# The end of a mixer by token tile ahead of a barrier, and a shared expert's down product moved behind the routed experts

## The diff under test

At the end of the mixer, VectorE takes the `y` items out of their banks (multiplied by the gain), while ScalarE takes the squares from the bank. The norm of `y`, the sum into `X`, the norm into `H2`, the turn into `HT` and the logits are made by token tile before the barrier, tiles 0 and 1 between the `y` products of tiles 2 and 3; only the logits of tile 3 stay behind the barrier. The shared expert's down product no longer fills the starting value of the sums, which are now both zeroed; it is made in the banks into which the last two experts' outputs are added, behind the loop, with its weights loaded there. Storing of `H2` comes ahead of the first experts' weights, and experts 3 and 2 are loaded in that order. At the end of the expert stage, VectorE alone makes the sums and the weighting that it shared with GpSimd, ScalarE makes part of the normed rows, and the turns of the first two tiles stand between the last products. Cut to its core:

```diff
         for c in range(4):
-            it.add(("y", c, tp), "act")
+            it.add(("y", c, tp), "dve")
...
+            def y_squares(c, tp):
+                item_full(act, ("y", c, tp))
+                if (c, tp) != (0, 0):
+                    act.wait_ge(s["y_squares"], 4 * tp + c)
+                for a in range(2):
+                    last = nc.scalar.activation(SQ[:, 256 * a:256 * (a + 1)], bank_of(("y", c, tp))[:, 256 * a:256 * (a + 1)], ACT.Square,
+                                                accum_out=YSUM[:, 2 * tp + a, c:c + 1])
+                last.then_inc(s["y_squares"], 1)
+
+            def y_root(tp):
                 act.wait_ge(s["y_ss"], tp + 1)
-                nc.scalar.activation(SS2[:, two], SS[:, two], ACT.Sqrt).then_inc(s["y_root"], 1)
-            for t in range(NT):
+                nc.scalar.activation(SS2[:, 2 * tp:2 * tp + 2], SS[:, 2 * tp:2 * tp + 2], ACT.Sqrt).then_inc(s["y_root"], 1)
+
+            def h2_squares(t):
                 act.wait_ge(s["mixed"], t + 1)
-                nc.scalar.activation(part(4096, D), X[:, t, :], ACT.Square, accum_out=mem["sums"][:, t:t + 1]).then_inc(
-                    s["next_sums"], 1)
-                act.wait_ge(s["next_sums"], t + 1)
+                nc.scalar.activation(SQ, X[:, t, :], ACT.Square, accum_out=XSUM[:, t:t + 1]).then_inc(s["h2_squares"], 1)
+                act.wait_ge(s["h2_squares"], t + 1)
+
+            def h2_root(t):
+                act.wait_ge(s["h2_mean"], t + 1)
+                nc.scalar.activation(XSUM[:, t:t + 1], XSUM[:, t:t + 1], ACT.Sqrt).then_inc(s["h2_root"], 1)
+
+            def turned_out(t, q, width):
+                act.wait_ge(s["ht_full"], 4 * t + q + 1)
+                lo = P * (t + 1) - width
+                nc.scalar.activation(HT[:, 2 * q:2 * q + 2, lo:lo + width], turned_rows(t, q, width), ACT.Copy).then_inc(
+                    s["ht_act"], 1)
+
+            for c in range(4):
+                y_squares(c, 0)
+            y_root(0)
+            for t in range(2):
+                h2_squares(t)
+            for t in range(2):
+                h2_root(t)
+            for c in range(3):
+                y_squares(c, 1)
+            turned_out(1, 0, 256)
+            turned_out(1, 2, 256)
+            y_squares(3, 1)
+            y_root(1)
+            h2_squares(2)
+            h2_root(2)
+            h2_squares(3)
+            h2_root(3)
+            for q in range(4):
+                turned_out(2, q, P)
+            turned_out(3, 0, P)
+            turned_out(3, 2, P)
...
+            def y_gained(c, tp):
+                dve.wait_ge(s["y_squares"], 4 * tp + c + 1)
+                gain = ROW[:, 0:1, 256 * c:256 * (c + 1)].to_broadcast([P, 2, 256])
+                v.tensor_tensor(Y[:, 2 * tp:2 * tp + 2, 256 * c:256 * (c + 1)], grid(bank_of(("y", c, tp))[:, :], 2), gain,
+                                ALU.mult).then_inc(s_dve, 1)
+
+            def y_mean(tp):
                 two = slice(2 * tp, 2 * tp + 2)
-                dve.wait_ge(s["y_sums"], 2 * tp + 2)
+                link(v.tensor_reduce(SS[:, two], YSUM[:, two, :], AX, ALU.add))
                 mark(v.tensor_scalar(SS[:, two], SS[:, two], 1.0 / D, EPS, ALU.mult, ALU.add), "y_ss", tp + 1)
+
+            def y_inverse(tp):
+                two = slice(2 * tp, 2 * tp + 2)
                 dve.wait_ge(s["y_root"], tp + 1)
                 link(v.reciprocal(SS2[:, two], SS2[:, two]))
-                for t in range(2 * tp, 2 * tp + 2):
-                    link(v.scalar_tensor_tensor(out=Y[:, t, :], in0=Y[:, t, :], scalar=SS2[:, t:t + 1],
-                                                in1=ROW[:, 0, :], op0=ALU.mult, op1=ALU.mult))
-                    mark(v.tensor_tensor(X[:, t, :], X[:, t, :], Y[:, t, :], ALU.add), "mixed", t + 1)
+
+            def mixed(t):
+                mark(v.scalar_tensor_tensor(out=X[:, t, :], in0=Y[:, t, :], scalar=SS2[:, t:t + 1], in1=X[:, t, :],
+                                            op0=ALU.mult, op1=ALU.add), "mixed", t + 1)
+
+            def h2_gained(t):
+                link(v.tensor_tensor(H2[:, t, :], X[:, t, :], ROW[:, 2, :], ALU.mult))
+
+            def h2_mean(t):
+                dve.wait_ge(s["h2_squares"], t + 1)
+                mark(v.tensor_scalar(XSUM[:, t:t + 1], XSUM[:, t:t + 1], 1.0 / D, EPS, ALU.mult, ALU.add), "h2_mean", t + 1)
+
+            def h2_rows(t):
+                dve.wait_ge(s["h2_root"], t + 1)
+                link(v.reciprocal(XSUM[:, t:t + 1], XSUM[:, t:t + 1]))
+                v.scalar_tensor_tensor(out=H2[:, t, :], in0=H2[:, t, :], scalar=XSUM[:, t:t + 1], in1=ROW[:, 1, :],
+                                       op0=ALU.mult, op1=ALU.add).then_inc(s["h2_ready"], 1)
+
+            def turned_out(t, q, width):
+                dve.wait_ge(s["ht_full"], 4 * t + q + 1)
+                lo = P * (t + 1) - width
+                v.tensor_copy(HT[:, 2 * q:2 * q + 2, lo:lo + width], turned_rows(t, q, width)).then_inc(s["ht_dve"], 1)
+
+            for c in range(4):
+                y_gained(c, 0)
+            y_mean(0)
+            y_inverse(0)
+            for t in range(2):
+                mixed(t)
+                h2_gained(t)
+            for t in range(2):
+                h2_mean(t)
+                h2_rows(t)
+            for c in range(3):
+                y_gained(c, 1)
+            turned_out(1, 1, 256)
+            turned_out(1, 3, 256)
+            dve.wait_ge(s["y_squares"], 8)
+            y_mean(1)
+            y_gained(3, 1)
+            y_inverse(1)
+            mixed(2)
+            h2_gained(2)
+            h2_mean(2)
+            mixed(3)
+            h2_rows(2)
+            h2_mean(3)
+            h2_gained(3)
+            h2_rows(3)
+            turned_out(3, 1, P)
+            turned_out(3, 3, P)
...
+            def turn_rows(t):
+                pe.wait_ge(s["h2_ready"], t + 1)
+                for k in range(KD):
+                    last = nc.tensor.transpose(turned_rows(t, k // 2, P)[:, k % 2, :], H2[:, t, k * P:(k + 1) * P], ident)
+                    if k % 2:
+                        last.then_inc(s["ht_full"], 1)
+
+            def logits(t):
+                for k in range(KD):
+                    mm(LOGITS[:, NE * t:NE * (t + 1)], HT[:, k, t * P:(t + 1) * P], WR[:, k, :], start=(k == 0),
+                       stop=(k == KD - 1))
+
             for tp in range(2):
                 for c in range(4):
                     tokens(("y", c), ("y", c, tp), tp, (yTH, yTL), "y_rest" if (c, tp) == (0, 0) else None)
-
-
-def moe(nc, sem, banks, mem, dram, s_unit, s_feed, stream, experts, rows, w_router, hand, then):
+                    if (c, tp) == (2, 1):
+                        turn_rows(0)
+                        turn_rows(1)
+            pe.wait_ge(s["wr_in"], 16)
+            pe.wait_ge(s["ht_act"], 2)
+            pe.wait_ge(s["ht_dve"], 2)
+            pe.wait_ge(*item_read(("y", 0, 1)))
+            for t in range(2):
+                logits(t)
+            turn_rows(2)
+            pe.wait_ge(s["ht_act"], 6)
+            logits(2)
+            turn_rows(3)
...
-            for n in LOADU:
+            for n in LOADU[0:2]:
                 sp.dma_start(mem["ring"][:, (n % RING) * UNIT:(n % RING + 1) * UNIT], stream[n]).then_inc(
                     s_unit[(n - U_MIX) % RING], 16)
-            for e in range(2):
-                sp.dma_start(guslot[e], experts[e, :, 0:GU]).then_inc(s_gu[e], 16)
-                sp.dma_start(dnslot[e], experts[e, :, GU:]).then_inc(s_dn[e], 16)
             for t in range(NT):
-                sp.wait_ge(s["h2_ready"], t + 1)
                 sp.dma_start(dram["xn"][t * P:(t + 1) * P, :], H2[:, t, :]).then_inc(s["h2_stored"], 16)
+            sp.dma_start(guslot[0], experts[0, :, 0:GU]).then_inc(s_gu[0], 16)
+            sp.dma_start(dnslot[0], experts[0, :, GU:]).then_inc(s_dn[0], 16)
+            sp.wait_ge(s["h2_stored"], 16 * NT)
+            sp.dma_start(guslot[1], experts[1, :, 0:GU]).then_inc(s_gu[1], 16)
+            sp.dma_start(dnslot[1], experts[1, :, GU:]).then_inc(s_dn[1], 16)
             sp.wait_ge(s["zero_ready"], 1)
-            for t in range(NT):
-                sp.dma_start(dram["sums"][1][t * P:(t + 1) * P, :], ZERO).then_inc(s["acc_stored"], 16)
-
-            for t in range(NT):
-                sp.wait_ge(s["f_copied"], 2 * t + 2)
-                sp.dma_start(dram["sums"][0][t * P:(t + 1) * P, :], F[:, t, :]).then_inc(s["acc_stored"], 16)
-            for e in (2, 3):
+            for k in range(2):
+                for t in range(NT):
+                    sp.dma_start(dram["sums"][k][t * P:(t + 1) * P, :], ZERO).then_inc(s["acc_stored"], 16)
+            for e in (3, 2):
+                if e == 2:
+                    sp.wait_ge(s["sh_full"], 4)
                 sp.dma_start(guslot[e], experts[e, :, 0:GU]).then_inc(s_gu[e], 16)
...
+            sp.wait_ge(s["gu_begun"], NE)
```

(155 more changed lines are left out.)

105 lines of the change are left out of this document (41 added, 64 removed).

## The program it belongs to

```
x   = x + gt1 * rms_norm(y @ w_out_result, g_post_mix)      # y is 512 x 1024
h2  = rms_norm(x, g_pre_ffn) * (1 + sc2) + sh2
scores = sigmoid(h2 @ w_router)                             # 64 experts, 8 chosen per token, in groups
f   = sum over chosen experts of weight * swiglu(h2[tokens], w_gu[e], w_down[e])
f   = f + swiglu(h2, w_sh_gu, w_sh_down)                    # the shared expert, width 256
x   = x + gt2 * rms_norm(f, g_post_ffn)
# second block: xn = rms_norm(x, gain); xn @ w_in, and so on
```

## Baseline

| | before |
|---|---|
| time, median of 3 runs | 2286.69 us (2284.7 to 2287.03) |
| time of the profiled execution | 2283.5 us |
| span of the profiled execution | 2281.8 us |
| TensorE (PE) busy | 2112.3 us, 93% |
| VectorE (DVE) busy | 1217.4 us, 53% |
| ScalarE (ACT) busy | 960.1 us, 42% |
| GpSimd (POOL) busy | 246.4 us, 11% |
| mean DMA rate | 172 GB/s |

### Profiler output for the unedited kernel

The page is one execution under the profiler, slowest core; times in us unless marked ns, Lnnn a source line. Parts: engine busy times, 40 slices in busy tenths (PEclk is TensorE's granted clock), DMA queues, the critical chain, the costliest instruction groups (busy, mean ns, idle before and its releaser), DMA issues.

```text
span 2281.8 us, 32594 instructions
## 1 busy us (share of the span) xinstructions
PE 2112.3 (93%) x12066; PEld 1702.8 (75%) x12067; DVE 1217.4 (53%) x2081; ACT 960.1 (42%) x1323; POOL 246.4 (11%) x221
## 2 busy tenths in 40 slices
PE   7999988995899879999988996998899999999998
PEld 4888877885477547766655764987887888899898
DVE  4858576354476536666664665437463344433433
ACT  4347464232166436665553653433432233412322
POOL 0003031000122212222221222000000000000000
PEclk9999989997999899999998998999999999999999
DMA  9821111244388739999995995211122223222221
GB/s 351 288 78 57 60 53 56 93 194 185 147 298 327 289 111 324 333 345 336 334 341 186 344 331 210 105 56 56 38 75 74 92 75 120 92 93 93 93 93 56
DMA packets 76656, 392.39 MB, mean 172 GB/s; under 512 B 16321, under 2 KB 32833, under 8 KB 46049
## 3 DMA queue, kind: packets, MB, share of 16 engines
q1 hardware_dynamic: 57506, 357.33, 41.7%
q0 software_dynamic: 19008, 33.22, 5.9%
HBM read 384.03 MB, written 42.48 MB: 187 GB/s over the span
## 4 chain that ended last, share of the span: by engine, by line
PE 56%; DMA 11%; DVE 4%; issue 2%; ACT 2%; ACTq 0%; POOL 0%; POOLq 0%; DVEq 0%; SPq 0%
PE bank L3067 16%; DMA ffn_sums<-moe_work 9%; PE bank L2070 6%; PE bank L2046 3%; PE bank L2050 3%; PE bank L2049 3%; PE bank L2744 3%; PE bank L2746 3%; PE bank L2745 3%; PE bank L2730 2%; PE bank L2731 2%; PE bank L2729 2%; DMA HT<-h_rows,adarow 2%; PE bank L2034 1%; PE bank L2004 1%
## 5 line engine op out<-in xcount | busy, mean ns | idle before, releaser
L2366 DVE TENSOR_TENSOR b_w_rest<-ring,b_w_high 128x2048 fp32r<-128x2048 f32 x63 | 144.4, 2292 | 183.3 <-ACT b_w_high L2361 183.0
L2070 PE MATMUL bank<-moe_work 128*128 128x512 f32 x512 | 235.2, 602 | 0.0
L2046 PE MATMUL bank<-moe_gu_high,moe_x_high 128*128 128x512 f32 x512 | 209.6, 409 | 13.8 <-issue 7.0
L1825 DVE TENSOR_TENSOR moe_gu_rest<-moe_work,moe_gu_high 128x2048 fp32r<-128x2048 f32 x64 | 143.8, 2288 | 126.1 <-ACT moe_gu_high L1593 126.0
L1825 DVE TENSOR_TENSOR moe_gu_rest<-ring,moe_gu_high 128x2048 fp32r<-128x2048 f32 x64 | 143.8, 2288 | 115.9 <-ACT moe_gu_high L1593 115.9
L2050 PE MATMUL bank<-moe_gu_high,moe_x_rest 128*128 128x512 f32 x512 | 203.5, 397 | 0.0
L2049 PE MATMUL bank<-moe_gu_rest,moe_x_high 128*128 128x512 f32 x512 | 203.0, 396 | 0.0
L2361 ACT ACTIVATE b_w_high<-ring 128x2048 fp32r<-128x2048 f32 x63 | 120.4, 1910 | 176.3 <-PE bank L3067 126.8
L2745 PE MATMUL bank<-b_w_rest,b_h_high 128*128 128x256 f32 x608 | 173.6, 285 | 0.0
L1614 ACT ACTIVATE moe_work<-bank,moe_work 128x512 f32<-128x512 f32 x124 | 78.5, 684 | 202.1 <-PE bank L2070 115.9
L2744 PE MATMUL bank<-b_w_high,b_h_high 128*128 128x256 f32 x544 | 159.1, 292 | 2.6 <-DVE b_h_rest L2396 2.4
(11 more groups left out here) (494 smaller groups left out, 5041.2 us busy)
## 6 DMA issues: line engine op xcount, KB each, us to landing
ring<-in_stream_dram SPq DMA_DIRECT2D x106, 1024.0 KB, 4.9
moe_work<-in_experts_dram SPq DMA_DIRECT2D x32, 2048.0 KB
moe_work<-in_experts_dram SPq DMA_DIRECT2D x64, 1024.0 KB
ring<-in_experts_dram SPq DMA_DIRECT2D x32, 2048.0 KB
X<-in_stream_dram SPq DMA_DIRECT2D x16, 512.0 KB, 7.9
mixer_work<-in_stream_dram SPq DMA_DIRECT2D x16, 512.0 KB, 6.6
X<-in_x_dram SPq DMA_DIRECT2D x8, 512.0 KB, 9.2
moe_work<-ffn_sums SPq DMA_DIRECT2D x8, 512.0 KB, 7.6
```

The lines of the kernel that those rows point to most:

```text
L1825: v.tensor_tensor(WL[o % 4][h], guslot[o % 4][:, HALF * h:HALF * (h + 1)], WH[o % 2][h], ALU.subtract).then_inc(s["w_rest"], 1)
L2046: first = mm(banks[2][:, :], xh[:, k, :], wh[h][:, c], start=(k == 0), stop=False)
L2070: last = mm(banks[bank + j][:, :], HDT[o % 2][:, k, :], w[:, k, 512 * j:512 * (j + 1)], start=(k == 0), stop=(k == 1))
L2366: nc.vector.tensor_tensor(WL[u % FEED], raw(u), high_at(u), ALU.subtract).then_inc(s["w_rest"], 1)
```

## Forecast, written ahead of the run

TensorE was taken as the engine that must not stop, its idle time and the awkwardly placed down product as the loss. Gains of 14 + 18 + 2 = 34 us gave 2253 us, range 2243 to 2264.

## On the chip

The edit saved 1.2% of the run time.

| | before | after |
|---|---|---|
| time, median (lowest to highest) | 2285.69 us (2282.88 to 2287.03), 4 runs | 2257.19 us (2255.79 to 2259.55), 4 runs |
| ratio, 95% interval | | 0.9881 (0.9867 to 0.9896) |
| span of the profiled execution | 2281.8 us | 2255.2 us |
| TensorE busy | 2112.3 us, 93% | 2112.0 us, 94% |
| VectorE busy | 1217.4 us | 1217.3 us |

What follows compares the result with a forecast made beforehand.

Steps and rivals of the forecast that it cites:

- the three steps: Gains forecast at the first shared product (14 us), from there to the first expert (18 us) and at the end (2 us).
- the step to the first shared product: Mixer's end: norming tiles 0 and 1 under products brings the first shared product from 568.3 to near 554 us, 14 us.
- The stretch to the first expert: Last index search to first expert product: 15.7 us down product becomes some 4 us of small steps; 18 us counted.
- The loop: Expert loop: itself unchanged, should only shift; no gain counted.
- The end: Behind the experts: moved products fill idle time; second block starts 4 us earlier, its second pair 2 us; 2 us gained.
- The strongest way to a slower time: Gather and weights queue behind stores, front gains only 10 us; down product adds 15 us at end: 2292 us; slower 0.03.

## Looking back

### Why the prediction was right, and which of its terms were mis-sized

**The main cause.** The kernel is 28.5 us faster (2285.69 to 2257.19 us) because TensorE's idle time was filled or taken away in front of the experts and behind them. The larger part is the shared down product: 15.7 us of products stood in front of all experts, and, now 14.4 us, they fill the time in which TensorE waits behind the last expert. With the product put back in front, together with its copies, its store and VectorE's old order around them, the kernel took 2274.97 us, 17.8 us more. With the products left out altogether at the end it took 2256.38 us, no different from 2257.19. They are free there and were not free in front. The other large part is the norming of token tiles 0 and 1 under the last products of the mixer: with those two tiles normed late the kernel took 2270.61 us, 13.4 us more.

The two prices add to 31.2 us, a little above the whole gain; the 95% interval of each of these runs is about 4 us to either side. They are not shares of the gain either: the changed kernel also gives 2.2 us back in the shared stage and waits 4.0 us for its first gather. The rest of the change at the end had no run of its own. It is seen in the run with the product put back: from the last expert product to the second block it took 22.3 us, where the kernel before, with the same products there, took 29.0; how much of these 6.7 us is kept to the end is not shown.

**The range and the sum.** The forecast was 34 us of gain, 2253 us, with a range of 2243 to 2264 us; the time is in the range, 4.2 us above the forecast. Each of the three steps that was said to gain gained, and the loop kept its length. In size, the step to the first shared product was off most, and one term was missing. By the trace the sum is 9.4 - 2.2 + 16.4 + 0 + 3.0 = 26.6 us, in the order in which the points follow, which is the difference between the two spans.

**The first shared product, said to come 14 us earlier.** It came 9.4 us earlier in the trace, and 11.0 us earlier when counted from the first `y` product. The step had two parts. The first was about 3 us of turns between the products and about 16 us behind them, up to the barrier. The second went from the barrier to the first shared product; with the last `y` product's end at 530.4 us in the kernel before and the shared product put near 554, some 4.6 us were left for it. The first part came out right in sum (19.5 in place of 19 us) by luck, as two errors cancel: the turns delayed the last product by 1.7 us only, and 17.8 us passed behind it, since TensorE also makes tile 2's logits there (3.7 us) before it turns tile 3. The second part was mis-sized: it took 7.4 us, because the shared weights needed 7.0 us to land. TensorE waited 3.6 us for them after its logits. With these loads issued ahead of the barrier the time fell to 2252.92 us.

**The shared stage, taken as unchanged.** It was not in the sum and grew by 2.2 us (32.3 to 34.5 us, from its first product's start to its last product's end). Its first 16 products took 16.1 us in place of 13.8, since TensorE came to them from a half idle stretch, with a granted clock of 0.50 and then 0.87 in place of 1.00. Filling time ahead of an engine also takes away the work that had kept its clock up.

**The stretch to the first expert, said to shrink by 18 us.** From the last shared product to the first expert product it went from 23.8 to 7.4 us, 16.4 us less. The step said that the gather of the first expert's rows would meet other traffic and took 1 to 2 us for it; the gather took 10.45 us and made TensorE wait 4.0 us. With the 2 MB of expert 3's weights held until the gather had landed, the gather took 6.35 us, TensorE did not wait, and the time was 2253.06 us. With the shared weights loaded ahead of the barrier as well it was 2246.94 us. So removing both waits gave 10.3 us, more than the 5.5 us by which the gain fell short of the forecast; part of these waits the forecast had allowed for.

**The loop, said only to shift.** 773.4 us against 773.3 us. It held.

**The end, said to gain 4 us at the second block's start and keep 2.** The start gained 4.5 us. The second block then took 1.5 us more, which leaves 3.0 us; a difference of 1.5 us there is within the spread of that stretch, so only the 4.5 us bear out the step. The strongest way to a slower time, that the product would fall whole onto the end's chain, did not happen at all: leaving the products out gained 0.8 us, within the spread. That run kept their weight load; the run with the product in front had neither, and its end stretch was 2.2 us shorter, so up to about 2 us may be the price of both together.

### What to carry to other kernels

Work whose result is needed only at the end need not stand at the front: look for a stretch in which the engine waits for others' chains, move it there, and check with a run that leaves the moved work out that it is free. Read in that run how busy the engine is and at what clock: here 14.4 us of products fewer were only 8.6 us of busy time fewer, as the granted clock fell from 1.00 to 0.74. When work is taken out ahead of a stage, ask what the stage now meets early: loads that were issued behind the same barrier, a gather among bulk transfers that used to be over, and a lower clock. A gather that the next step waits for should go before weights that are needed two steps later, and loads whose buffers are free should not wait for a barrier.

### What the runs showed of the hardware that was not expected

A gather of 128 rows took 10.45 us from issue to landing in a window in which the DMA engines moved 427 GB/s in all, and 6.35 us when 2 MB of that traffic were held (348 GB/s around it). A transfer of 1 MB issued behind the barrier after one of 32 KB only, ahead of 1 MB more and 2 MB of stores, still took 7.0 us to land (6.7 to 7.2 us in five traces). And the position of the first `y` product moved between 477.9 and 485.2 us in traces of kernels that are alike up to there; why was not looked into.
